# End of attention: the first retention chunk's value and gate projections placed among the last head's value steps

**Profile.** One profiled execution on the slowest core, in us unless ns is written; L12 is line 12 of the kernel. 1 busy time (PEld: TensorE's weight loads), 2 busy tenths in 40 slices (PEclk: granted clock), 3 DMA queues, 4 the chain that ended last, 5 costly groups with the idle time before them and its releaser, 6 DMA issues.

```text
span 1468.2 us, 26697 instructions; the slowest of 8 cores (1457.3 to 1468.2 us)
## 1 busy us (share of the span) xinstructions
PE 1386.1 (94%) x8972; PEld 749.2 (51%) x9083; DVE 831.3 (57%) x1602; ACT 596.6 (41%) x1317; POOL 282.4 (19%) x343
## 2 busy tenths in 40 slices
PE   5999989999699989999999999999999999999996
PEld 2445656666454444445555555555455455444443
DVE  2224447777846565554443356455755756747786
ACT  4555436666346556673222235422022021021665
POOL 2111215444404345442000011100000000000111
PEclk9999999999799999999999999999999999999999
DMA  9553253341642224107311062949999999991122
GB/s 216 139 89 108 93 114 88 65 91 39 128 105 88 69 68 80 38 21 161 84 30 29 1 176 83 150 72 165 168 175 147 178 150 174 150 150 47 65 81 87
DMA packets 51532, 152.72 MB, mean 104 GB/s; under 512 B 5692, under 2 KB 27161, under 8 KB 46280
## 3 DMA queue, kind: packets, MB, share of 16 engines
q0 software_dynamic: 8352, 43.52, 20.2%
q10 hardware_dynamic: 1540, 44.00, 15.9%
q1 hardware_dynamic: 41508, 63.49, 14.7%
HBM read 173.67 MB, written 64.81 MB: 162 GB/s over the span
## 4 chain that ended last, share of the span: by engine, by line
PE 86%; DVE 5%; issue 3%; ACT 2%; DMA 2%; POOL 1%; SPq 0%; another core or an unknown queue 0%; DVEq 0%; ACTq 0%; POOLq 0%
PE psum L286 76%; DMA xu<-x 2%; PE psum L710 1%; PE psum L653 1%; PE psum L679 1%; POOL sm L1970 1%; DVE sm L1845 1%; PE psum L293 1%; PE psum L784 1%; PE psum L1094 0%; PE psum L1033 0%; DVE xb L1771 0%; PE psum L692 0%; PE psum L744 0%; PE psum L826 0%
## 5 line engine op out<-in xcount | busy, mean ns | idle before, releaser
L286 PE MATMUL psum<-h2T,wm 128*128 128x411 bf16 (+1 forms) x1280 | 226.0, 339 | 5.3 <-DMA wm<-w_up 4.2
L286 PE MATMUL psum<-wm,rT 128*128 128x512 bf16 x996 | 221.5, 379 | 1.7 <-DVE xb L1762 0.2
L1342 ACT ACTIVATE rl<-psum 128x411 f32<-128x411 f32 (+1 forms) x160 | 82.0, 513 | 315.8 <-PE psum L286 315.7
L1771 DVE TENSOR_TENSOR xb<-psum,xb 128x512 f32<-128x512 f32 x256 | 174.9, 690 | 36.4 <-DVE xb L1771 29.7
L286 PE MATMUL psum<-wr,hT 128*128 128x512 bf16 x738 | 174.0, 381 | 4.5 <-issue 1.8
L286 PEld LDWEIGHTS psum<-h2T,wm 128*128 128x128 bf16 x1280 | 124.5, 98 | 105.1 <-issue 8.7
L1780 DVE TENSOR_TENSOR rT<-psum,rl 128x411 bf16<-128x411 f32 (+1 forms) x160 | 93.7, 586 | 131.7 <-ACT rl L1342 131.7
L286 PEld LDWEIGHTS psum<-wm,rT 128*128 128x128 bf16 x1024 | 99.5, 98 | 117.3 <-issue 1.1
L286 PE MATMUL psum<-hT,wqk 128*128 128x512 bf16 x610 | 146.7, 381 | 3.1 <-ACT q1T L1154 1.6
L286 PE MATMUL psum<-hT,t1w 128*128 128x411 bf16 (+1 forms) x640 | 118.3, 337 | 1.7 <-ACT sg L1393 1.7
L286 PEld LDWEIGHTS psum<-wr,hT 128*128 128x128 bf16 x768 | 71.2, 98 | 78.6 <-issue 4.5
(11 more groups left out here) (237 smaller groups left out, 1967.3 us busy)
## 6 DMA issues: line engine op xcount, KB each, us to landing
ks<-ck ACTq DMA_DIRECT2D x16, 1023.5 KB, 37.9
vs<-cv ACTq DMA_DIRECT2D x16, 1023.5 KB, 29.8
wm<-w_up POOLq DMA_DIRECT2D x8, 1024.0 KB, 48.6
wm<-w_dn POOLq DMA_DIRECT2D x8, 1024.0 KB, 42.0
y<-xb SPq DMA_DIRECT2D x16, 512.0 KB, 2.6
kt<-rk SPq DMA_DIRECT2D x17, 432.0 KB, 3.7
xb<-x SPq DMA_DIRECT2D x14, 512.0 KB, 10.1
wr<-w_ret POOLq DMA_DIRECT2D x6, 1024.0 KB, 11.9
```

The source lines that it names most:

```text
L286: ins = T.matmul(out, lhsT=l, rhs=r, start=(i == 0), stop=(i == n - 1))
L1342: A.activation(out=rl[nu % 4][:, 0:w], in_=ps[:, nu % 4, 0:w], func=AF.Relu).then_inc(*act_up("rl", j, fi, bi))
L1771: V.tensor_tensor(out=xv, in0=ps[0:rows, bank_of["dn", j, t, hf], :], in1=xv, op=ALU.add).then_inc(*dve_dn("dadd", j, t, hf))
```

**Timings so far.**

| | value |
|---|---|
| time, median of 3 runs (lowest, highest) | 1466.29 us (1464.77, 1466.35) |
| profiled execution, span of the slowest core (core 0) | 1468.2 us |
| spans of the 8 cores in it | 1457.3 to 1468.2 us |
| PE busy (matmul) | 1386.1 us, 94% of the span |
| DVE, ACT, POOL busy | 831.3, 596.6, 282.4 us |
| chain that ended last, by engine | PE 86%, DVE 5%, issue 3%, ACT 2%, DMA 2% |

**Task.**

```python
h = rms_norm(x, ln1)
rq, rk, rv, rg, aq, ak, av, gr, ga = jnp.split(h @ w_in_l, split_idx, axis=-1)
# attention: three groups (window, dilation) = (128,1), (512,4), (2048,16), four heads of 128 each;
# the last `window` keys and values of each group are outputs too (new_k_w128_prompt, new_k_w512_prompt, ...)
# retention, 16 prompt chunks of 128 tokens (and the sample tokens), 8 heads, key width 64, value width 128:
rq = rotary(rq, pos); rk = rotary(rk, pos) * (RET_DK ** -0.5)
scores = einsum('bihk,bjhk->bhij', q, k) * decay
o_in = einsum('bhij,bjhv->bihv', scores, v)
o_cross = einsum('bihk,bhkv->bihv', q, state) * q_decay
new_state = state * exp(C * log_gamma) + einsum('bjhk,bjhv->bhkv', k * k_decay, v)
ret_out = silu(rg) * group_norm(o_in + o_cross)
```

**Modification.** Six edits. The key rows of the last head move from steps 69 and 72 to steps 74 and 76. Of chunk 0 all six projections, not two, are made inside the attention pipeline, at steps 80, 83, 85, 87, 94 and 97; chunk 1's query projection moves from step 88 to 81 and into PSUM bank 4, its key projection stays at step 90. ACT copies chunk 0's values and applies silu to its gate in the same steps, with waits for the probability tiles whose memory they take. The rotary steps move by one or two. Iteration -1 keeps only the turning of queries and keys. Weight 1 is loaded at step 79, behind the last key rows, instead of step 75; weights 4 and 5 at step 84 instead of 88. Three small operations of the sample tokens' scores are done together at the end.

```diff
@@ -436,7 +436,7 @@
     EXTRA[16] += [("smV", 2)]
     for h in range(4):
         for i, it in enumerate((("smA", h), ("smQ", h), ("kc1", h), ("kc0", h))):
-            EXTRA[20 * h + ((10, 12, 14, 16) if h == 0 else (4, 6, 9, 12))[i]].append(it)
+            EXTRA[20 * h + ((10, 12, 14, 16), (4, 6, 9, 12), (4, 6, 9, 12), (4, 6, 14, 16))[h][i]].append(it)
     FIRST = []
     for t in range(16):
         FIRST.append(("v", 0, t))
@@ -502,8 +502,8 @@
     hpad = view_hpad.rearrange("p (k n) -> p k n", k=8)
     rst = [sm[:, 128 * i:128 * i + 112] for i in range(2)]
     SEQ = [0, 1, 2, 3, 4, 5, 16] + list(range(6, 16))
-    EARLY = {83: (0, 1), 88: (1, 0), 90: (1, 1)}
-    ROPE = {85: (0, 0), 87: (0, 1), 93: (1, 0), 95: (1, 1)}
+    EARLY = {81: (1, 0), 83: (0, 1), 85: (0, 2), 87: (0, 3), 90: (1, 1), 94: (0, 4), 97: (0, 5)}
+    ROPE = {84: (0, 0), 86: (0, 1), 92: (1, 0), 93: (1, 1)}
     NCH = 17
     c_mk, c_g8, c_stp, c_sts, c_ss = [board.line("c_" + n) for n in ("mk", "g8", "stp", "sts", "ss")]
     kt_in = board.line("kt_in")
@@ -719,7 +719,11 @@
             end = ("rvv", c, j)
         else:
             end = ("silu", c, j)
-        b = gbank(("rg", c, j), end)
+        if (c, j) == (1, 0):
+            b = bank_of["rg", c, j] = 4
+            claim(b, end)
+        else:
+            b = gbank(("rg", c, j), end)
         pe.wait_ge(*at("wr", j))
         if c == 16:
             pe.wait_ge(*at("hpad"))
@@ -950,6 +954,7 @@
             p = SEQ[i - 1] if i >= 1 else None
             if i == -1:
                 pe_ret_turn(n, 0)
+                continue
             if n is not None:
                 pe_ret_gemm(n, 2)
             if c is not None and c != 16:
@@ -1269,6 +1274,12 @@
                 act_project(it)
                 if it in TURN_AFTER:
                     act_turn_k2(TURN_AFTER[it])
+            if s in EARLY:
+                c, j = EARLY[s]
+                if j >= 4:
+                    act_ret_gate(c, c, j)
+                elif j >= 2:
+                    act_ret_v(c, c, j)
         for i in range(-1, NCH):
             c = SEQ[i] if i >= 0 else None
             n = SEQ[i + 1] if i + 1 < NCH else None
@@ -1395,12 +1407,16 @@
 
     def act_ret_v(c, i, j):
         act.wait_ge(*at("rg", c, j))
+        if i == 0:
+            act.wait_ge(*at("pt", 53))
         if i >= 2:
             act.wait_ge(*at("out", SEQ[i - 2]))
         A.copy(out=rv[i % 2][:, 512 * (j - 2):512 * (j - 1)], in_=bank(bank_of["rg", c, j])).then_inc(*act_mix("rvv", c, j))
 
     def act_ret_gate(c, i, j):
         act.wait_ge(*at("rg", c, j))
+        if i == 0:
+            act.wait_ge(*at("pt", 63))
         if i >= 3:
             act.wait_ge(*at("ro", SEQ[i - 3]))
         A.activation(out=gs[i % 3][:, 512 * (j - 4):512 * (j - 3)], in_=bank(bank_of["rg", c, j]),
@@ -1570,9 +1586,9 @@
         dve.wait_ge(*at("sm1", n))
         V.tensor_reduce(out=sc_s[:, 16 * g + h:16 * g + 16:4], in_=smq[n % 2].rearrange("p (b e) -> p b e", b=4), axis=AX.X,
                         op=ALU.add).then_inc(*dve_smp("sm2", n))
-        if h == 3:
+        for g in range(3) if n == 11 else ():
             v = sc_s[:, 16 * g:16 * g + 16].rearrange("p (b h) -> p b h", b=4)
-            dve.wait_ge(*at("sm2", n))
+            dve.wait_ge(*at("sm2", 9 + g))
             dve.wait_ge(*at("bs", 2))
             V.scalar_tensor_tensor(out=v, in0=v, scalar=scale, in1=bs[:, 4 * g:4 * g + 4].unsqueeze(1).broadcast_to([128, 4, 4]),
                                    op0=ALU.mult, op1=ALU.add).then_inc(*(dve_smp("ssd") if g == 2 else dve_smp("ssg", g)))
@@ -1948,14 +1964,14 @@
             if s == 59:
                 pool.wait_ge(*at("g", *qk_item(59)))
                 load_ret(0)
-            if s == 75:
-                pool.wait_ge(*at("g", *qk_item(79)))
+            if s == 79:
+                pool.wait_ge(*at("g", "kc0", 3))
                 load_ret(1)
             if s == 80:
                 pool.wait_ge(*at("sco", 79))
                 for j in range(2, 4):
                     load_ret(j)
-            if s == 88:
+            if s == 84:
                 for j in range(4, 6):
                     load_ret(j)
         for i in range(-1, NCH):
```

**After the run.** Change in run time: +1.0%.

The changed kernel takes 1480.85 us (median of 4 runs, lowest 1478.46) against 1466.32 us before: a ratio of 1.0101, 95% interval 1.0087 to 1.0114. It is 1.0% slower, where 1460.3 us was forecast.

What follows compares the result with a forecast made beforehand. TensorE was taken as full until 368 us and from 422 us, idling between. Terms: -6.9 - 2.3 + 2.4 + 1 + 0.5 = -5.3 us, with 0.7 us for the clock -6.0 us: 1460.3 us, range 1456.5 to 1465.0.

Steps and rivals of the forecast that it cites:

- the full stretch: TensorE's timeline until 368 us and again from 422 us, where the prediction took it to have no idle time.
- 1 us for the staging copies: Copies of the last head's key rows on VectorE, said to set the pace there: give back 1 us of gain.
- The strongest objection in the forecast: Last head: weights 1 to 3 land up to 9 us late, TensorE waits, whole gain goes, 1469 us; no separate chance.
- Rows out of the full stretch, -2.3 us: Last head's key rows leave TensorE's full time before 368 us: `kc1` 1.95 us, `kc0` about 0.4, together 2.3 us less.
- The block behind attention, -6.9 us: Block at 422.60 us: four of five projections leave TensorE's full time, 8.58 x 4/5 = 6.9 us less.
- The same work in the last head, +2.4 us: The 6.9 us of projections enter the last head; some 4.5 us fall into idle time, 2.4 us lengthen it.
- 0.5 us for ScalarE: Last head: the silu table load and copies on ScalarE give back about 0.5 us of gain.
- The clock, -0.7 us: TensorE with fewer gaps should keep its granted clock better, a further gain of 0.7 us.

**Why the prediction was wrong.**

**The main cause.** The change made the kernel 1.0% slower because of the moved key rows, not because of the projections. The last head's merge writes its first table over the buffer from which the last 64 KB of key rows are stored to HBM. With the rows four steps later, the store runs beside 3 MB of retention weights and lands 16.3 to 25.5 us after its issue (3.8 to 6.8 us with those weights held back), and TensorE idles 14.3 to 25.6 us before the merge, against 1.3 to 1.6 before. With only the rows moved, and weight 1 behind them, the otherwise unchanged kernel took 1480.5 us, as long as with the whole change. With the rows put back in the changed kernel it took 1464.5, and with the rows late but the merge given other memory 1467.5.

**The step that failed.** The forecast gave the move of the key rows three terms: 2.3 us less TensorE work in the full stretch, 1 us for the staging copies on VectorE, and nothing for what follows a copy. The row of a projection ends in PSUM, but the item ends when its store has landed, and the code before the merge waits for exactly that. The missing term measured 17.2 us in the median core (18.5 less 1.3). It could have been read before: `dve_spread` names the wait, and the store's issue stands on SyncE's timeline. The strongest objection in the forecast came near it: weights 1 to 3 late on loaded DMA queues, 1469 us. It looked for the victim among the projections, which need the weights, and not at the store that moves beside them. It also had the times of the loads wrong: it let weight 1 come 9 us later and run into the other two where these were. Weight 1 was issued 2 us later (median 370.8 against 368.8 us) and the other two 7.3 us earlier (372.6 against 379.9), as their load waits for the scores, which came sooner; so 3 MB were asked for within 1.9 us.

**Rows out of the full stretch, -2.3 us, less 1 us for the staging copies: the first held, the second did not show.** Counted from SyncE's first load of sample queries, TensorE was ready for the merge after 33.6 us before (median) and after 28.8 with the rows moved alone. Of these 4.8 us, 2.5 are the small VectorE operation told of next: on the two cores where that was quick before, it was 31.1 us, and 31.1 less 28.8 is 2.3 us. The operation is quick everywhere with the rows late (0.18 to 0.92 us instead of 4.48): SyncE no longer stands at the key rows' store in its program and issues the second of the sample loads 2.2 us after the first instead of 8.8, weight 1's load comes later, and the two no longer meet.

**The small operations, no term at all: a miss.** I read the 3.43 us gap on TensorE as VectorE setting the pace and passed over the edit that does the three small score operations of the sample tokens together. On six of eight cores one of them took 4.48 us, begun while GpSimd was issuing weight 1's load and held through four products of GpSimd behind it, and 1.4 us of the gap was its doing: where it took 0.27 or 0.43 us, and on all cores with the edit alone, the gap is 2.06 us or a little less. With the edit alone the merge could start 30.5 us after the sample load instead of 33.6, and the kernel took 1463.0 against 1466.35 us; but the interval of the ratio, 0.9975 to 1.0005, does not exclude that the slowest core gained nothing. All edits together brought the 33.6 us to 28.4, where the rows moved alone gave 28.8: with the rows late, little is left for this edit to do.

**The block behind attention, -6.9 us: held nearly.** Four of the five projections behind attention were to leave there. From the turning of chunk 0 to the first product with the retention's result it is 239.1 us before and 233.2 after, 5.9 less.

**The same work in the last head, +2.4 us, and 0.5 us for ScalarE: too small.** The forecast let 4.5 of the 6.9 us of projections fall into idle time. From the start of the merge to the turning of chunk 0 it is 38.5 us before and 43.2 after; with the rows back 43.3, with the merge in its own memory 45.8. The idle time in this stretch did not shrink, 8.5 us before and 9.1 after. That the stretch grew by 4.7 and not by 6.9 us goes with a granted clock of 0.90 instead of 0.81: TensorE was busy 34.7 us instead of 29.6. Of the idle time, what ended with ScalarE rose from 1.1 to 3.4 us, more than the forecast 0.5, and what ended with VectorE fell from 5.5 to 4.1. The longest single wait for ScalarE is behind the gate projection; ScalarE and TensorE, core 2 after:

```profile
434.03 1.28 ACT L1422 ACT_TABLE_LOAD   x1 [1.41 <-PE psum L286]
435.32 0.60 ACT L1422 ACTIVATE gs<-psum 128x512 f32<-128x512 f32 x1
435.81 1.07 ACT L1205 COPY pT<-psum 128x512 bf16<-128x512 bf16 x2
```

```profile
436.54 0.60 PE L710 MATMUL psum<-pT,v__76 128*128 128x128 bf16 x4 [1.92 <-ACT pT L1205]
```

The load of silu's table and the gate's activation stand in front of the copy that TensorE waits for (1.56 to 1.92 us on the eight cores). Late weights do not explain the growth: in the changed kernel no core waits over 1 us for them in this stretch, with the rows put back one does (2.3 us), and both take 43.2 and 43.3 us. With the merge in its own memory seven of eight cores wait for them, up to 6.54 us; with the rows back and weight 1 loaded four steps sooner four cores do, and the time stays at 1465.4 us. With the rows back, three cores kept a granted clock of 1.00 in the stretch and took 39.2 to 40.5 us; the five at 0.86 to 0.92 took 42.6 to 47.4. No run changed the silu or its place alone, so how the growth divides stays open.

**What the projections gave.** By the profiled executions 5.9 less 4.7, about 1.2 us in the median core. Over the repeated runs nothing shows: with them (rows put back) 1464.5 us, half a microsecond below the unchanged kernel on the same chip; with the small operations together and no projection moved 1463.0, 3.4 below; and in the median core both are 3.4 us below.

**The sum.** The steps of the median core, 5.2 us sooner at the merge, 17.2 us of wait, 4.7 more in the last head and 5.9 less behind it, add up to 10.8 us. Over the repeated runs the cores of the changed kernel have a median span of 1473.6 us, those of the unchanged kernel 1461.8 and 1462.0 on two chips.

**The clock, -0.7 us: the direction held in the last head, the gain did not show in the time.** The granted clock of that stretch rose from 0.81 to 0.90. The long wait took it the other way: TensorE had nothing to do from 376 us on, and on core 2 the granted clock was 0.50, the lower of its two levels (1.2 GHz), in every stretch from 382 to 402 us. Over the whole span the median core had 0.986 before and after, and 0.991 with the rows back.

**Two rules beside the trace.** The small store's landing was seen on core 2 only at 401.1 us, after DMA traffic had fallen from 196 to 44 GB/s. The Trainium skill, "DMA: Bandwidth & Descriptors", section "Queues, rings and completion order", states that a DMA's semaphore increment lands only after every earlier write of that DMA engine, across its queues. The trace agrees in direction; the runs do not separate this from plain sharing of the engines. The small VectorE operation, 0.17 us alone, took up to 0.92 us where it came during GpSimd's products, with the rows moved alone, and ended with the product then running. The Trainium skill, "SBUF — State Buffer", section "SBUF: two separate sides", states that a VectorE operation with two SBUF inputs and a GpSimd operation that reads SBUF exclude each other, and that the later one blocks. With these 0.92 us the trace agrees. The 4.48 us go beyond it: there the operation began at 367.08 us (core 2), before the first product (367.50) and during GpSimd's issue of a load (366.89), and was held through all four.

**What to carry to other kernels.**

An item of work ends where its last reader lets the buffer go; before moving it, look for who waits for its store, and whether the new time of the store falls beside large loads. Of a gap on the limiting engine, open the row of the engine named in it: an operation that takes 25 times its usual time is a part of the gap that an edit can remove, here 1.4 of 3.4 us. Work moved into a stretch with idle time does not have to land in the idle time: here it stayed at 9 us, and the moved projections brought their weights and ScalarE's work along. Before times of two executions are compared, count both from an instruction that no edit moves.

**What the hardware showed that I had not expected.**

- A 64 KB store issued beside 3 MB of weight loads landed 16.3 to 25.5 us after its issue, although on core 0 it was issued 0.1 us before two of the three loads; with the loads held back it was 3.8 to 6.8 us.
- Issuing a DMA is not always cheap: on one core of eight SyncE took 5.09 us to issue the 432 KB load and 2.69 us for the 64 KB store while 3 MB of weights moved, and with the rows moved alone one core took 4.11 us for the store; elsewhere it was 0.37 to 0.40 us. Everything behind them in SyncE's program is that much later.
- VectorE's 128x16 operation (0.17 us alone) was held 4.48 us through four GpSimd products in a row, to the end of the last, on the six cores where it began 0.19 us after GpSimd's issue of a load. Where it began within a row of products, with no load being issued, it got in at the next change of product, after at most 0.92 us.
